# First feed-forward walked from last token to first, and two weight units of the second read with a step of eight

### What does this kernel compute?

```python
def conv_ffn(h, w_up, w_dw, b_dw, w_down):
    u = h @ w_up                                  # 1024 -> 2 x 2816
    u = causal_dwconv(u, w_dw, b_dw)              # 3 taps along the tokens
    gate, val = jnp.split(u, 2, axis=-1)
    return (jax.nn.silu(gate) * val) @ w_down     # 2816 -> 1024

for l in range(DEPTH):                            # DEPTH = 2
    ...
    x = x + conv_ffn(rmsnorm(x, g_ffn[l]), w_up[l], w_dw_f[l], b_dw_f[l], w_down[l])
```

### What was edited?

`products` gets an argument `turned`. With "tokens", the moving operands and the PSUM target are walked with a step of minus one; all up and down matmuls of the first feed-forward get it. With "columns", the stationary operand is column k, k + 8, k + 16, ... of the unit instead of 128 neighbouring ones; units 2 and 3 of the second feed-forward's up projection get it, and the host lays those two units out accordingly.

```diff
+DOWN_TURNED = ("tokens", None)
...
-            def products(dst, slot, k, hi, lo, start, stop):
-
-                MM(dst, w_hi[slot][:, k, :], hi, start=start, stop=False)
-                MM(dst, w_hi[slot][:, k, :], lo, start=False, stop=False)
-                return MM(dst, w_lo[slot][:, k, :], hi, start=False, stop=stop)
+            def products(dst, slot, k, hi, lo, start, stop, turned=None):
+
+                high, low = w_hi[slot][:, k, :], w_lo[slot][:, k, :]
+                if turned == "columns":
+                    high, low = (w[slot][:].rearrange("p k c -> p (k c)")[:, k::KT] for w in (w_hi, w_lo))
+                if turned == "tokens":
+                    dst, hi, lo = dst[:, ::-1], hi[:, ::-1], lo[:, ::-1]
+                MM(dst, high, hi, start=start, stop=False)
+                MM(dst, high, lo, start=False, stop=False)
+                return MM(dst, low, hi, start=False, stop=stop)
...
             def ffn(l, up, dn, name, no):
                 a0 = accs_before(up)
-                unit(up, a0, first=KT * no, hook={KT - 1: lambda: stat(name)})
-                unit(up + 1, a0 + 1, hook={KT - 1: lambda: cast(name)})
-                unit(up + 2, a0 + 2, wait_acc=False, dst=bank[4])
-                unit(up + 3, a0 + 3, wait_acc=False, dst=bank[5])
+                turned = "tokens" if l == 0 else None
+                unit(up, a0, first=KT * no, hook={KT - 1: lambda: stat(name)}, turned=turned)
+                unit(up + 1, a0 + 1, hook={KT - 1: lambda: cast(name)}, turned=turned)
+                by_column = "tokens" if l == 0 else "columns"
+                unit(up + 2, a0 + 2, wait_acc=False, dst=bank[4], turned=by_column)
+                unit(up + 3, a0 + 3, wait_acc=False, dst=bank[5], turned=by_column)
                 with pe.Fori(1, UP_UNITS // 4) as g:
                     for j in range(4):
-                        unit(up + j, a0 + j, g=g)
+                        unit(up + j, a0 + j, g=g, turned=turned)
...
                                     last = products(acc[(a0 + m) % 2][:], u % SLOTS, k, hid_hi[:, t, :],
-                                                    hid_lo[:, t, :], t == 0, t == FT - 1)
+                                                    hid_lo[:, t, :], t == 0, t == FT - 1, DOWN_TURNED[l])
...
-        parts += [_pairs(up, slice(0, DFF), slice(DFF, 2 * DFF)), _tiles(a["w_down"][l])]
+        up = _pairs(up, slice(0, DFF), slice(DFF, 2 * DFF))
+        if l == 1:
+            up[2:4] = up[2:4].reshape(2, P, KT, P).swapaxes(2, 3).reshape(2, P, UNIT)
+        parts += [up, _tiles(a["w_down"][l])]
```

More of the change, by code:

```diff
@@ L1973, in _ @@
             MM = nc.tensor.matmul
-            def products(dst, slot, k, hi, lo, start, stop):
-                MM(dst, w_hi[slot][:, k, :], hi, start=start, stop=False)
-                MM(dst, w_hi[slot][:, k, :], lo, start=False, stop=False)
-                return MM(dst, w_lo[slot][:, k, :], hi, start=False, stop=stop)
+            def products(dst, slot, k, hi, lo, start, stop, turned=None):
[7 more added lines that the diff above has]
+                return MM(dst, low, hi, start=False, stop=stop)
             def unit(u, a, hi=xs_hi, lo=xs_lo, width=T, first=None, hook=None, g=0, first_sem=None, lead=0,
                      before=(), freed=None, wait_acc=True,
-                     dst=None):
+                     dst=None, turned=None):
                 slot = u % SLOTS
@@ L1995, in unit @@
                         pe.wait_ge(split_lo if first_sem is None else first_sem, first + min(k + lead, KT - 1) + 1)
-                    last = products((acc[a % 2] if dst is None else dst)[:, 0:width], slot, k, hi[:, k, :], lo[:, k, :], k == 0, k == KT - 1)
+                    last = products((acc[a % 2] if dst is None else dst)[:, 0:width], slot, k, hi[:, k, :], lo[:, k, :], k == 0, k == KT - 1, turned)
                     if freed is not None and k < KT - 1:
```

### What does the profiler show before the change?

The page is one execution under the profiler, slowest core; times in us unless marked ns, Lnnn a source line. Parts: engine busy times, 40 slices in busy tenths (PEclk is TensorE's granted clock), DMA queues, the critical chain, the costliest instruction groups (busy, mean ns, idle before and its releaser), DMA issues.

```text
span 1618.5 us, 23394 instructions
## 1 busy us (share of the span) xinstructions
PE 1585.6 (98%) x8332; PEld 1256.6 (78%) x8332; DVE 900.6 (56%) x1463; ACT 722.2 (45%) x1131; POOL 714.2 (44%) x406
## 2 busy tenths in 40 slices
PE   8899999999999999999999999999999999999998
PEld 7556688888888887666788888888887777888776
DVE  7787545554541123556466676621176864687765
ACT  6433544444432224544355555533335653445542
POOL 4433244344444444544344444444444543335531
PEclk9999999999999999999999999999999999999999
DMA  7211132332333332255322333233331553224541
GB/s 255 72 53 53 53 110 87 103 104 91 91 112 109 100 106 69 86 137 140 95 92 86 96 104 100 85 127 96 123 112 48 163 148 124 98 80 114 158 144 52
DMA packets 57580, 168.87 MB, mean 104 GB/s; under 512 B 10272, under 2 KB 10400, under 8 KB 57504
## 3 DMA queue, kind: packets, MB, share of 16 engines
q1 hardware_dynamic: 55968, 163.53, 33.1%
q10 hardware_dynamic: 1536, 4.33, 0.9%
HBM read 141.08 MB, written 2.10 MB: 88 GB/s over the span
## 4 chain that ended last, share of the span: by engine, by line
PE 79%; DVE 10%; issue 4%; SPq 3%; ACT 3%; POOL 1%; DMA 0%; DVEq 0%; ACTq 0%; POOLq 0%
PE banks L1977 22%; PE banks L1979 22%; PE banks L1978 22%; PE banks L2023 2%; PE banks L2024 2%; PE banks L2025 2%; SPq L666 2%; PE banks L2254 1%; PE banks L2582 1%; SPq L642 1%; PE banks L2169 1%; DVE roped L1767 1%; DVE chain L1560 1%; DVE qk L1768 1%; ACT prob_c L843 1%
## 5 line engine op out<-in xcount | busy, mean ns | idle before, releaser
L690 POOL TENSOR_TENSOR w_lo<-raw,w_hi 128x1024 fp32r<-128x1024 f32 x252 | 610.9, 2433 | 687.5 <-ACT w_hi L776 687.2
L1977 PE MATMUL banks<-xs_hi,w_hi 128*128 128x512 f32 (+2 forms) x1488 | 589.8, 396 | 5.1 <-DVE xs_lo L1622 1.6
L1979 PE MATMUL banks<-xs_hi,w_lo 128*128 128x512 f32 (+2 forms) x1488 | 576.4, 387 | 0.0
L1978 PE MATMUL banks<-xs_lo,w_hi 128*128 128x512 f32 (+2 forms) x1488 | 575.8, 387 | 0.0
L776 ACT ACTIVATE w_hi<-raw 128x1024 fp32r<-128x1024 f32 x255 | 263.7, 1052 | 234.9 <-PE banks L1979 196.5
L1977 PEld LDWEIGHTS banks<-xs_hi,w_hi 128*128 128x128 f32 x1488 | 279.5, 188 | 79.4 <-issue 22.8
L1979 PEld LDWEIGHTS banks<-xs_hi,w_lo 128*128 128x128 f32 x1488 | 279.4, 188 | 57.7
L1978 PEld LDWEIGHTS banks<-xs_lo,w_hi 128*128 128x128 f32 x1488 | 279.9, 188 | 52.4 <-issue 0.5
L1977 PE MATMUL banks<-hid_hi,w_hi 128*128 128x512 f32 x352 | 136.9, 389 | 0.0
L1979 PE MATMUL banks<-hid_hi,w_lo 128*128 128x512 f32 x352 | 136.9, 389 | 0.0
L1978 PE MATMUL banks<-hid_lo,w_hi 128*128 128x512 f32 x352 | 136.9, 389 | 0.0
(11 more groups left out here) (276 smaller groups left out, 1966.3 us busy)
## 6 DMA issues: line engine op xcount, KB each, us to landing
raw<-wstream SPq DMA_DIRECT2D x255, 512.0 KB, 3.6
swap_c<-prob_c SPq DMA_DIRECT2D x256, 64.0 KB, 2.0
swap_f<-prob_f SPq DMA_DIRECT2D x88, 80.0 KB, 2.1
x<-xT SPq DMA_DIRECT2D x4, 512.0 KB, 9.6
out<-pt SPq DMA_DIRECT2D x8, 256.0 KB, 2.1
memx<-memT SPq DMA_DIRECT2D x4, 256.0 KB, 5.0
ws_sb<-wsT ACTq DMA_DIRECT2D x2, 512.0 KB, 4.2
rope_sb<-rope ACTq DMA_DIRECT2D x2, 512.0 KB, 6.3
```

What stands on the lines that cost most here:

```text
L690: nc.gpsimd.tensor_tensor(w_lo[s][:].rearrange("p k c -> p (k c)"), raw[s][:], w_hi[s][:].rearrange("p k c -> p (k c)").bitcast(f32), SUB) ...
L1977: MM(dst, w_hi[slot][:, k, :], hi, start=start, stop=False)
L1978: MM(dst, w_hi[slot][:, k, :], lo, start=False, stop=False)
L1979: return MM(dst, w_lo[slot][:, k, :], hi, start=False, stop=stop)
```

### How long did it take before?

| what | value |
|---|---|
| time, median of 3 runs | 1620.16 us (1619.82 to 1620.36) |
| span of the profiled execution | 1618.5 us |
| TensorE matmul busy | 1585.6 us, 98% |
| TensorE weight load busy (overlaps matmuls) | 1256.6 us, 78% |
| VectorE busy | 900.6 us, 56% |
| ScalarE busy | 722.2 us, 45% |
| GpSimd busy | 714.2 us, 44% |
| share of TensorE in the chain that ended last | 79% |

### What was expected?

The prediction took TensorE to bound the kernel where the change acts. It summed 1620.2 + 0 (backward walk) + 3.5 (strided weight loads) = 1623.7 us, with a range of 1619 to 1655 us.

### Did it help?

The kernel now needs 0.68% more time.

| | time, median | runs | ratio to before |
|---|---|---|---|
| before | 1620.16 us | 3 (1619.82 to 1620.36) | |
| after | 1631.12 us | 3 (1630.98 to 1631.38) | 1.0068, 95% interval 1.0048 to 1.0087 |

The change costs 10.96 us, 0.68%. The forecast was 1623.7 us with a range of 1619 to 1655.

A forecast was written before the change was run, and what follows sets the result against it.

The forecast's parts named there:

- What bounds the stretch: First feed-forward, up and down stages: TensorE busy 234.00 of 234.00 us and 116.00 of 116.00 us, every added nanosecond paid.
- The 0.225 us between starts: Up stage of the first feed-forward: distance between matmul starts, taken from 234.00 us over 1040 starts.
- The price of walking backwards: First feed-forward, 1584 matmuls: reversed operands expected to cost nil or a few nanoseconds, entered as 0 in the sum.
- the one term that the sum did have: Second feed-forward, 48 strided weight loads: 48 x 0.073 us, adding 3.5 us.
- the whole margin of 0.2%: Whole kernel: the outcome of a time within 0.2% of before, given a chance of 0.42.
- neighbours stay neighbours on both sides: First feed-forward matmuls: source and target turn together, still 512 columns each, so price nil or a few nanoseconds.
- The feared halving of the rate: First feed-forward: columns stream at half rate, 0.213 us added 1584 times, 337 us; chance about one in five.
- The strided stationary operand: Second feed-forward, 48 loads of words 32 bytes apart: load 0.295 us, matmul step about 0.30 us, 3.5 us more.
- has to be over when the next matmul starts: Second feed-forward: a 0.19 us load must end before the next matmul 0.2265 us later, some 0.04 us spare.

### Why the prediction had the direction and too small a size

**The main cause.** Nearly all of the 10.96 us come from reading the moving operand of the first feed-forward (the activations, one column for each token) backwards. With only that read reversed, PSUM written forwards and the strided units left out, the kernel took 1630.65 us against 1620.23 us, 10.42 us more. The distance between the starts of two matmuls of 512 columns goes from 0.2267 to 0.2333 us, and TensorE is busy without a break while 1584 of them run: 1584 x 0.0067 = 10.6 us. The rest are the two strided units, which alone cost 0.85 us. Together that is 11.3 us by the two runs (10.42 + 0.85), beside 10.96 us measured for the whole.

**What bounds the stretch: right.** The prediction said that TensorE fills both stages of the first feed-forward, so that every nanosecond added to a matmul is paid. After the change it is busy for 234.00 of 234.00 us and 116.00 of 116.00 us, with 1010 and 499 instructions where there had been 1040 and 514. The 0.225 us between starts that the prediction got from 234.00 us over 1040 was a little low, because that count holds short matmuls too; the timeline gives 0.2267 us. The sum did not use it.

**The price of walking backwards: the step that failed.** The prediction said "nil or a few nanoseconds" for each matmul and then entered 0 in the sum. A few nanoseconds would have been near: it is 6.7. But that times 1584 is 10.6 us, and the reversed read alone measured 10.42 us, three times the one term that the sum did have. The count was worked out in the same text, and it made 2 ns into 3.2 us, the whole margin of 0.2%. A price thought to be between 0 and some nanoseconds had to be entered as its middle, not as its lower end.

**Which side pays.** The prediction argued that neighbours stay neighbours on both sides, where tokens are read and where PSUM is written, and took the two sides together. With only the PSUM write reversed the kernel took 1620.23 us, no change. With read and write walked backwards inside eight blocks of 64 tokens, the blocks in forward order, the cost was 10.20 us, so neither the starting point nor the number of backward runs matters.

**The feared halving of the rate: not here, but real.** The prediction gave one in five to a rate at which columns stream cut in half, 337 us, though its range ended at 1655 us, far below the 1957 us that this would have meant. A step of minus one does not halve the rate; a read with a step of plus two does. With it the kernel took 1975.13 us, 354.9 us more, and a matmul started every 0.451 us. That the distinction is one between neighbours in either order and words with a gap between them fits these three walks (plus one, minus one, plus two), but how the read is served inside was not measured.

The Trainium skill, "Advanced Engine Details and Errata", section "SBUF Cachelines", asks for at least two accesses on each 16-byte line to hide the latency of the memory. If two are also enough, a step of two in 4-byte words, which leaves two words on a line, would be free. The measured 0.451 us against 0.2267 us disagrees with that, and the measurement decides.

**The strided stationary operand: right that it costs, too dear by a factor of four.** The forecast was a load of 0.295 us, with 48 matmuls so set about 0.30 us apart, and 3.5 us in all (3.3 us with 0.295 unrounded). The load grew more, to 0.33 us, but cost less, 0.9 us by the trace, and the kernel with the strided units alone took 1621.08 us, 0.85 us more. The failed step is that a load "has to be over when the next matmul starts". In the changed kernel a load begins at 831.53 us and lasts 0.33 us, the next begins at 831.78 us, and so does the matmul that uses the first. The records of loads overlap one another, and the matmul starts while its load's record still runs; what counts is the distance between the starts of loads, 0.245 us, only 0.018 us above the 0.2267 us that the matmuls needed anyway.

**The direction and the range: partly luck.** Two errors went in opposite directions: 3.5 us for a part that cost 0.9, and 0 us for a part that cost 10.4. The forecast of a slower kernel rested on the strided loads alone, and these slowed it by 0.05%; that it became 0.68% slower is the work of the part entered at nothing. The range held 1631.12 us because it was wide: no term of the sum leads to its upper end of 1655 us.

**What stays open.** Why a backward read costs 6.7 ns, and whether per matmul or per column, was not shown. With the matmuls of 256 columns that project the memory walked backwards instead, no price was seen (0.118 us between starts against 0.120 us forwards). The weight loads also start about every 0.12 us there and may have hidden it.

### What carries over to other kernels?

Where one engine runs without a gap, multiply any doubt of a few nanoseconds by the number of instructions before entering it as zero: 6.7 ns were 10.6 us here. In these matmuls of 512 columns in float32r a reversed order was free on the PSUM side and cost 3% of the distance between starts on the moving side, while a step of two on the moving side doubled that distance. A record's duration is not its cost in a pipeline: read the distance between starts, for weight loads as for matmuls.

### What did the runs show of the hardware that was not expected?

- In float32r at 512 columns and a granted clock of 1.00, matmuls start 0.2267 us apart with the moving operand read forwards, 0.2333 us backwards, and 0.451 us with a step of two.
- A backward walk of the PSUM columns is free: with that alone reversed in 1584 matmuls the kernel took 1620.23 us, the same as before. The Trainium skill, "Advanced Engine Details and Errata", section "PSUM Cachelines", asks that every two consecutive elements be contiguous; a backward walk keeps such pairs and the run shows no loss, and no run here tried a write with gaps.
- A weight load with a step of 32 bytes lasts 0.33 instead of 0.19 us, but the next can start 0.245 us after it.
